# Eight tokens innermost in the one-hot tiles of a routed feed-forward layer

**Profiler page.** One profiled execution on the slowest core, in us unless ns is written; L12 is line 12 of the kernel. 1 busy time (PEld: TensorE's weight loads), 2 busy tenths in 40 slices (PEclk: granted clock), 3 DMA queues, 4 the chain that ended last, 5 costly groups with the idle time before them and its releaser, 6 DMA issues.

```text
span 2198.1 us, 25786 instructions
## 1 busy us (share of the span) xinstructions
PE 2109.9 (96%) x10458; PEld 1755.1 (80%) x10458; DVE 1349.4 (61%) x1789; ACT 1049.1 (48%) x1249; POOL 30.7 (1%) x41
## 2 busy tenths in 40 slices
PE   7999789998999999999999999999999999999997
PEld 6887678887888787788777777888888888888886
DVE  4555764555555565555575655689888746666664
ACT  5444654445444454444557545545545444443442
POOL 1000000000000000000100000000000000000000
PEclk9999999999999998999999999999999999999999
DMA  7554325554455441555543443477699997766772
GB/s 256 188 184 171 134 78 186 184 189 172 155 191 192 153 153 64 175 187 192 195 164 144 153 172 126 163 238 239 230 272 270 277 329 298 282 264 258 264 262 86
DMA packets 95301, 433.73 MB, mean 197 GB/s; under 512 B 7536, under 2 KB 40448, under 8 KB 50384
## 3 DMA queue, kind: packets, MB, share of 16 engines
q1 hardware_dynamic: 93856, 426.50, 55.4%
q0 software_dynamic: 1328, 5.58, 0.8%
HBM read 397.45 MB, written 34.60 MB: 197 GB/s over the span
## 4 chain that ended last, share of the span: by engine, by line
PE 73%; issue 18%; DVE 4%; ACT 4%; DMA 1%; POOL 0%; DVEq 0%; POOLq 0%; SPq 0%; ACTq 0%
PE bank L250 22%; PE bank L252 22%; PE bank L251 22%; PE bank L255 3%; PE bank L1856 2%; DVE w_lo L240 1%; PE bank L693 1%; PE bank L715 1%; ACT w_hi L235 1%; ACT x_hi L277 1%; ACT gated L304 1%; DVE stat L761 0%; DVE x_lo L286 0%; PE bank L1689 0%; DMA parked_a<-one_i 0%
## 5 line engine op out<-in xcount | busy, mean ns | idle before, releaser
L240 DVE TENSOR_TENSOR w_lo<-raw,w_hi 128x2048 fp32r<-128x2048 f32 x340 | 778.9, 2291 | 493.8 <-ACT w_hi L235 493.6
L235 ACT ACTIVATE w_hi<-raw 128x2048 fp32r<-128x2048 f32 x340 | 650.9, 1914 | 634.6 <-PE bank L252 621.7
L250 PE MATMUL bank<-w_hi,x_hi 128*128 128x512 f32 (+1 forms) x2092 | 828.5, 396 | 32.4 <-DVE x_lo L286 13.4
L252 PE MATMUL bank<-w_hi,x_lo 128*128 128x512 f32 (+1 forms) x2092 | 816.0, 390 | 0.0
L251 PE MATMUL bank<-w_lo,x_hi 128*128 128x512 f32 (+1 forms) x2092 | 815.7, 390 | 0.0
L250 PEld LDWEIGHTS bank<-w_hi,x_hi 128*128 128x128 f32 x2092 | 394.8, 189 | 113.9 <-ACT x_hi L277 16.9
L252 PEld LDWEIGHTS bank<-w_hi,x_lo 128*128 128x128 f32 x2092 | 394.8, 189 | 83.1
L251 PEld LDWEIGHTS bank<-w_lo,x_hi 128*128 128x128 f32 x2092 | 395.3, 189 | 77.1
L250 PE MATMUL bank<-w_hi,a_hi 128*128 128x512 f32 x624 | 245.7, 394 | 12.5 <-ACT a_hi L439 5.8
L252 PE MATMUL bank<-w_hi,a_lo 128*128 128x512 f32 x624 | 243.8, 391 | 0.0
L251 PE MATMUL bank<-w_lo,a_hi 128*128 128x512 f32 x624 | 243.8, 391 | 0.0
(11 more groups left out here) (177 smaller groups left out, 1240.1 us busy)
## 6 DMA issues: line engine op xcount, KB each, us to landing
raw<-in_w SPq DMA_DIRECT2D x340, 1024.0 KB, 4.8
parked_t<-arena SPq DMA_DIRECT2D x32, 512.0 KB, 8.9
arena<-parked_t SPq DMA_DIRECT2D x8, 2048.0 KB, 10.1
arena<-parked_a SPq DMA_DIRECT2D x32, 512.0 KB, 5.7
parked_a<-one_i SPq DMA_DIRECT2D x21, 512.0 KB, 7.2
parked_a<-mid SPq DMA_DIRECT2D x11, 512.0 KB, 7.3
h<-in_x SPq DMA_DIRECT2D x2, 512.0 KB, 5.5
one_i<-in_alibi POOLq DMA_DIRECT2D x1, 1024.0 KB, 5.3
```

The lines of the kernel that those rows point to most:

```text
L235: act.activation(w_hi[:, u % RING, :, :], raw[:, u % RING, :, :], ACT.Copy).then_inc(*act_done.mark("w_hi", u))
L240: e.tensor_tensor(w_lo[:, u % RING, :, :], raw[:, u % RING, :, :], f32(w_hi[:, u % RING, :, :]), ALU.subtract).then_inc(*dve_done.mark("w_ ...
L250: pe.matmul(out, hi, w_hi[:, s, b, 0:width], start=start, stop=False)
L252: return pe.matmul(out, lo, w_hi[:, s, b, 0:width], start=False, stop=stop)
```

**Old kernel.**

| | us |
|---|---|
| median of 3 runs (2199.24 to 2199.95) | 2199.38 |
| profiled execution, its time | 2199.95 |
| its span in the profile | 2198.1 |
| TensorE matmul busy | 2109.9 (96%) |
| TensorE weight load busy | 1755.1 (80%) |
| VectorE busy | 1349.4 (61%) |
| ScalarE busy | 1049.1 (48%) |

**Reference program.**

```python
def token_chunk(xc):                                   # 128 tokens
    q = (xc @ w_q).reshape(PEER_TOK_CHUNK, PEER_HEADS, 2, half)
    s = jnp.einsum("thpd,hpnd->thpn", q, subkeys)
    s1, i1 = lax.top_k(s[:, :, 0], PEER_TOPK)
    s2, i2 = lax.top_k(s[:, :, 1], PEER_TOPK)
    cand_s = (s1[..., :, None] + s2[..., None, :]).reshape(PEER_TOK_CHUNK, PEER_HEADS, kk)
    cand_i = (i1[..., :, None] * PEER_NKEYS + i2[..., None, :]).reshape(PEER_TOK_CHUNK, PEER_HEADS, kk)
    top_s, top_pos = lax.top_k(cand_s, PEER_TOPK)
    e = jnp.take_along_axis(cand_i, top_pos, axis=-1)
    g = jax.nn.softmax(top_s, axis=-1)
    a = jax.nn.gelu(jnp.einsum("td,thkd->thk", xc, w_down[e]))
    return jnp.einsum("thk,thkd->td", g * a, w_up[e])
```

**Patch.** The token's place in the one-hot tiles.

Before, a tile held four token pairs, in each the 128 keys, and the two tokens of a pair innermost. After, the eight tokens of the octet lie innermost, under the 128 keys. So the matmul of one token reads its 128 columns, and loads its 128 weights, at a step of 8 elements in place of 2. The key numbers in `iota_rep` are repeated eight times in place of twice, and the three multiplications by the pieces of the gate weight become one instruction.

```diff
-        iota_rep = sb("iota_rep", [NKEYS, 2], BF16)
+        iota_rep = sb("iota_rep", [NKEYS, OCT], BF16)
...
-        hot_j = view(4096, N_STAGES * 2048).bitcast(BF16).rearrange("p (s k o n t) -> p s k o n t", s=N_STAGES, k=4, o=OCT // 2, t=2)
-        hot_i = view(10240, N_STAGES * 512).bitcast(BF16).rearrange("p (s o n t) -> p s o n t", s=N_STAGES, o=OCT // 2, t=2)
+        hot_j = view(4096, N_STAGES * 2048).bitcast(BF16).rearrange("p (s k n t) -> p s k n t", s=N_STAGES, k=4, t=OCT)
+        hot_i = view(10240, N_STAGES * 512).bitcast(BF16).rearrange("p (s n t) -> p s n t", s=N_STAGES, t=OCT)
...
-            def token_cols(row):
-                cols = routed[:, row, o * OCT:(o + 1) * OCT].rearrange("p (o t) -> p o t", t=2)
-                return cols.unsqueeze(2).broadcast_to([P, OCT // 2, NKEYS, 2])
-
-            every = iota_rep[:, :, :].unsqueeze(1).broadcast_to([P, OCT // 2, NKEYS, 2])
+            def token_cols(first, k, n):
+                cols = routed[:, first:first + k, o * OCT:(o + 1) * OCT]
+                return cols.unsqueeze(2).broadcast_to([P, k, n, OCT])
+
...
-            dve.tensor_tensor(hot_j[:, slot, 0, :, :, :], every, token_cols(1),
-                              ALU.is_equal).then_inc(*dve_done.mark("hot_j", o))
-            dve.tensor_tensor(hot_i[:, slot, :, :, :], every, token_cols(0), ALU.is_equal)
+            dve.tensor_tensor(hot_j[:, slot, 0:1, :, :], iota_rep[:, :, :].unsqueeze(1),
+                              token_cols(1, 1, NKEYS), ALU.is_equal).then_inc(*dve_done.mark("hot_j", o))
+            dve.tensor_tensor(hot_i[:, slot, :, :].unsqueeze(1), iota_rep[:, :, :].unsqueeze(1), token_cols(0, 1, NKEYS),
+                              ALU.is_equal)
             dve.wait_ge(*dve_done["hot_j", o])
-            for k in range(3):
-                last = dve.tensor_tensor(hot_j[:, slot, 1 + k, :, :, :], hot_j[:, slot, 0, :, :, :], token_cols(2 + k), ALU.mult)
-            last.then_inc(*dve_done.mark("hot", o))
+            dve.tensor_tensor(hot_j[:, slot, 1:4, :, :], hot_j[:, slot, 0:1, :, :].broadcast_to([P, 3, NKEYS, OCT]),
+                              token_cols(2, 3, NKEYS), ALU.mult).then_inc(*dve_done.mark("hot", o))
...
-                    last = pe.matmul(bank[banks[j // 4]][:, j % 4 * P:(j % 4 + 1) * P], hot_i[:, slot, j // 2, :, j % 2],
-                                     hot_j[:, slot, 1 + k, j // 2, :, j % 2], start=k == 0, stop=k == 2)
+                    last = pe.matmul(bank[banks[j // 4]][:, j % 4 * P:(j % 4 + 1) * P], hot_i[:, slot, :, j],
+                                     hot_j[:, slot, 1 + k, :, j], start=k == 0, stop=k == 2)
...
-                    dve.tensor_copy(iota_rep[:, :, :], const("iota").unsqueeze(2).broadcast_to([P, NKEYS, 2])).then_inc(
+                    dve.tensor_copy(iota_rep[:, :, :], const("iota").unsqueeze(2).broadcast_to([P, NKEYS, OCT])).then_inc(
```

**Outcome.**

| | before | after |
|---|---|---|
| median, us | 2199.31 | 2376.45 |
| runs, lowest to highest, us | 2199.13 to 2199.95 (4) | 2375.54 to 2378.48 (4) |
| span of the profiled execution, us | 2198.1 | 2377.2 |
| mean granted clock of TensorE | 0.987 | 0.949 |

What follows compares the result with a forecast made beforehand. TensorE was taken to bound the scatter stage, so VectorE's 4.5 us saving counted nothing. Its scatter matmuls, 44.3 us of the chain, were taken as nearly doubled: +42 us on about 2199, giving 2241 us, range 2198 to 2285.

Steps and rivals of the forecast that it cites:

- TensorE bounds the stage: Where one-hot tiles are built and multiplied, about 1,576 to 1,766 us: TensorE busy all 50.00 us per stretch, VectorE some 42 to 43.
- merged multiplication: On VectorE: three multiplications (1.89 us) become one of 1.75 us; 32 octets free about 4.5 us, none on the path.
- The step that failed: Scatter matmuls, 44.3 us of the chain: reading at 16 bytes instead of 4 nearly doubles them, +42 us; slower had chance 0.78.
- the two sums: From VectorE's 64-byte-step row: factor 1.70 on 44.3 us gives +31 us; 0.73 ns on each of 768 x 128 columns, +72 us.
- the weights' wide step: Scatter matmuls' weights, like the moving tile, are read at 8 elements (16 bytes); no separate size given.
- The other outcome that the prediction named: TensorE's reads hide the step: scatter pitch stays 57.7 ns, time about 2199 us; same had chance 0.19.

**Why the prediction had the direction and missed the size.**

The main cause: TensorE streams the moving one-hot tile at a step of 16 bytes in place of 4, and then each of its 128 columns takes 1.83 ns in place of 0.45. The pitch of the 768 scatter matmuls, from one start to the next, went from 57.7 ns (48 in 2.77 us) to 235 ns (24 in 5.63 us), and with the moving tile alone at the wide step and the weights as before the kernel took 2377.17 us, against 2376.45 us with the whole change and 2199.31 us before. TensorE is busy for 50.00 us of every 50.00 us of the stage, before and after, so what its matmuls lose is lost at the end:

- 768 x (234.6 - 57.7 ns) = +136 us for the reads themselves;
- the remaining 41 us for large matmuls that run at half clock. The scatter matmuls come in 24 unbroken groups, and behind each of them the large matmuls start 0.43 us apart for a while in place of 0.23. Summed over the chain of the trace, some 220 of some 650 large matmuls took more than 0.30 us, 43 us above 0.23 us each; before the change none did.

Two rivals fall by the traces. The 235 ns stand where VectorE is idle (24 matmuls in 5.63 us, VectorE 0.00 us busy) and, within 2 ns, where no DMA moves data, so traffic beside TensorE does not make them. And a step of 4 elements doubled the pitch with the three multiplications of the kernel before, so the merged one is not needed for it.

Point by point:

- That TensorE bounds the stage and that the layout lengthens its chain was right: nothing that VectorE saved came out at the end. Its merged multiplication took 1,751 ns, as estimated, in place of 1.89 us for three, and its wait for TensorE grew from 22.9 to 186.4 us.
- The step that failed is the price of the wide read, a term of the sum that was mis-sized. The prediction carried the slowdown of a VectorE read at a step of 64 bytes (1,061 ns for 512 elements against 685 ns for contiguous ones) over to TensorE, and settled near a doubling, +42 us. That lay between the two sums that it drew from this row, +31 and +72 us, and no row gave the choice. The runs showed a factor of 4.07, 1.38 ns more per column, +136 us: more than either sum. A ratio, or an excess, belongs to the engine that it was read on: VectorE's contiguous pace is about 1.04 ns an element (2,290 against 686 ns for 2,048 and 512), TensorE's columns took 0.45 ns, so the same time for a read weighs more on TensorE. Taken whole, less the fixed part of 151 ns that the two contiguous sizes give, the same VectorE row gives (1,061 - 151) / 512 = 1.78 ns per element, near TensorE's 1.83 ns per column; that the two have one cause was not tested.
- How the price goes with the step shows in the four steps tried. Steps of 2, 4, 8 and 16 elements gave a pitch of 58, 119, 235 and 237 ns: it doubles with the step up to 8 bf16 elements and then stays. That fits one access of about 1.83 ns for each 16 bytes touched, four columns to an access at a step of 2. Whether the read sets the pitch at a step of 2 is not shown, as the large matmuls' columns also take 0.45 ns (0.23 us for 512). The Trainium skill (SBUF — State Buffer, under Door 1) names lines of 16 bytes, and the level stretch from 8 to 16 elements agrees. It also asks only two hits per line for full speed; with four tokens innermost two columns share 16 bytes, and at a granted clock of 1.00 the pitch was 119 ns, twice the 57.7 of a step of 2; the kernel took 2242.83 us, 2.0% more than before. There the measurement decides.
- The prediction named the weights' wide step beside the moving tile's and did not price the two apart. With only the weights at the wide step the kernel took 2204.68 us, 0.2% more: their load grew from 97 to 145 ns, but it runs beside the matmul, and the pitch rose only to about 66 ns.
- A second term was left out altogether: the clock. The prediction priced the rest of the stage at the full clock of the trace before. After, the granted clock read 0.50 behind the groups of scatter matmuls and 0.70 to 0.76 over stretches of 50 us of the stage. With the same matmuls dealt out in threes and sixes between the large ones, the kernel took 2350.15 us and the clock read 0.86 to 1.00 over stretches of 50 us: 26.3 us came back with no work left out. With four tokens innermost, at 119 ns a matmul and in the same groups of 24 and 48, the clock read 1.00 throughout the stage.
- The other outcome that the prediction named, that TensorE's reads hide the step and the pitch stays at 57.7 ns, is refuted by the 235 ns.

**What to carry to other kernels.**

Before a layout is changed for the engine that writes it, look at how the engine that bounds the stage will read it: for TensorE's moving operand count how many columns share 16 bytes. With four the scatter matmuls kept 57.7 ns here, with two they took 119 ns, with one 235 ns. Price a strided read by its absolute time per element, not by another engine's slowdown factor: in this one case VectorE's 1.78 ns on each of 768 x 128 columns gives 175 us for the scatter matmuls, which took 180 us. When matmuls get slower, read the granted clock of what follows them too, and try short groups of the slow ones between fast ones: here that took 2350.15 us in place of 2376.45.

**What the runs showed of the hardware that was not expected.**

- The pace of the matmuls that read at a step of 16 bytes does not follow the clock: 233 ns at a granted clock of 0.51, 235 ns at a mean of 0.80. The large matmuls beside them do follow it, 0.43 us at 0.50 and 0.23 us at 0.99.
- TensorE with a matmul in flight all the time (busy 50.00 of 50.00 us) still lost its clock, to the 1.2 GHz level, when matmuls of 128 columns took 235 ns each in groups of 24 and 48; at 119 ns each, in the same groups, it kept 1.00.
- The two operands differ widely at the same step of 16 bytes: the moving read alone cost 177 us, its effect on the clock included, the weights alone some 5 us.
